# A decoder trunk on eight cores: feed-forward norms ahead of the barrier, two transposing banks, and a new order of small steps

## The diff under test

- Feed-forward: each half of a tile is transposed into a bank of its own (7 and 6) and waits for the copy of the same half of the tile before, not of the half before. The squares of all 17 tiles but one are taken by ACT in the attention stage, each behind its tile's last add, and so are the reciprocal roots by POOL; tiles 0 and 1 are scaled by DVE and tile 0 transposed ahead of the barrier. The first two chunks of w_up are loaded in the attention stage, into a place of their own.
- Attention: the squares of tiles 0 to 3, the scaling of tile 0 and the transposes of its first half move ahead of the barrier before the stage; a tile's two halves of transposes lie on either side of the first score. ACT empties all 16 halves of V·w_co, DVE none.
- Samples' mixer step and K, V: `lead` fixes the order of the first seven steps (PE and ACT "abbbaaa", DVE "aaabbba"; a is the samples' strand), the rest is merged as before.
- Mixer: the two gate products (4 columns each) go to partitions 0 and 32 of one bank and alternate in k, where one followed the other; the convolution's taps alternate between two channel blocks.

```diff
@@ -65,6 +65,13 @@
             ib += 1
+
+
+def lead(order, a, na, b, nb):
+
+    for c in order:
+        next(a if c == "a" else b)
+    merge(a, na - order.count("a"), b, nb - order.count("b"))
@@ -267,7 +274,8 @@
         mvT = sb("mvT", [128, 8, MEM], BF16, [mvT_at])
-        sqj = sb("sqj", [128, 2, D], BF16, [mvT_at + 4096])
+        sqj = sb("sqj", [128, D], BF16, [mvT_at + 4096])
+        sqf = sb("sqf", [128, 2, D], BF16, [mvT_at])
         mkT = sb("mkT", [128, 8, MEM], BF16, [hT_at])
@@ -294,20 +301,24 @@
         scT = sb("scT", [128, 2, R, 4], F32, pl)
+        nsta_at = pl[0]
+        nsta = sb("nsta", [128, 33, 2], F32, pl)
         assert pl[0] <= early_at
...
         aT = sb("aT", [128, 8, NP + R], BF16, pl)
-        Wup = sb("Wup", [128, 3, 8, 512], BF16, pl)
+        Wup = sb("Wup", [128, 3, 8, 512], BF16, [early_at])
         Wdn = sb("Wdn", [128, 3, 4, 1024], BF16, pl)
...
         yo = sb("yo", [128, 2, D], F32, pl)
+        assert pl[0] <= nsta_at
...
         PT = PS[:, 7, :].bitcast(BF16).rearrange("p (a b x) -> p a b x", a=2, b=4)
+        PF = [PS[:, 7 - i, :].bitcast(BF16)[:, 0:512].rearrange("p (b x) -> p b x", b=4) for i in range(2)]
         PSB = PS[:, 3:5, :].rearrange("p a (b x) -> p a b x", b=2)
@@ -441,13 +452,33 @@
             t = n % N_PER - N_ATT
-            return nsta[0:rows, t, :] if 0 <= t < 16 and n < DEPTH * N_PER else nst[0:rows, n % 8, :]
+            return nsta[0:rows, t, :] if 0 <= t < 33 and n < DEPTH * N_PER else nst[0:rows, n % 8, :]
+
+        SQ = list(range(4))
+        for it in range(18):
+            if it + 4 < 16:
+                SQ.append(it + 4)
+            if it >= 3:
+                SQ.append(16 + it - 3)
+        SQ += [32, 31]
+
+        def sq_at(n):
+
+            t = n % N_PER - N_ATT
+            if n >= DEPTH * N_PER or not -1 <= t < 33:
+                return n
+            return n + 4 if t < 0 else n - 1 if t < 4 else n - t + SQ.index(t)
...
             if 0 <= t < 16 and n < DEPTH * N_PER:
-                e.wait_ge(s_ss, n - 1)
-                junk = sqj[0:rows, t % 2, :]
+                if t > 0:
+                    e.wait_ge(s_ss, sq_at(n - 1) + 1)
+                junk = sqj[0:rows, :] if t >= 4 else hn[0:rows, (n - t) % 2, :]
+            elif 16 <= t < 33 and n < DEPTH * N_PER:
+                if t >= 18:
+                    e.wait_ge(s_ss, sq_at(n - 2) + 1)
+                junk = sqf[0:rows, t % 2, :] if t != 31 else rl[0:rows, 1, :].bitcast(BF16)
             else:
@@ -456,15 +487,15 @@
             ns = nslot(n, rows)
-            e.wait_ge(s_ss, n + 1)
+            e.wait_ge(s_ss, sq_at(n) + 1)
             e.tensor_scalar(out=ns[:, 1:2], in0=ns[:, 0:1], scalar1=1.0 / D, scalar2=EPS,
                             op0=ALU.mult, op1=ALU.add).then_inc(s_r0, 1)
-            e.wait_ge(s_r0, n + 1)
+            e.wait_ge(s_r0, sq_at(n) + 1)
             e.tensor_tensor(out=ns[:, 1:2], in0=ns[:, 1:2], in1=mhalf[0:rows, 0:1],
...
         def dve_scale(e, n, xin, rows):
-            e.wait_ge(s_rs, n + 1)
+            e.wait_ge(s_rs, sq_at(n) + 1)
             e.scalar_tensor_tensor(out=hn[0:rows, n % 2, :], in0=xin, scalar=nslot(n, rows)[:, 1:2], in1=gbc[0:rows, :],
@@ -524,11 +555,11 @@
             e.wait_ge(s_hT, 2 * (l * N_PER + N_MIX + GT * g + GT))
-            for q in range(2):
-                for k in range(8):
-                    if g == 0 and q == 0 and k == 0:
-                        e.wait_ge(s_win["g"], 16 * (l + 1))
-                    ins = e.matmul(ps[0:4, q * GW:(q + 1) * GW], lhsT=Win[:, k, 2048 + 4 * q:2052 + 4 * q], rhs=hx[:, k, :],
+            for k in range(8):
+                if g == 0 and k == 0:
+                    e.wait_ge(s_win["g"], 16 * (l + 1))
+                for q in range(2):
+                    ins = e.matmul(ps[32 * q:32 * q + 4, 0:GW], lhsT=Win[:, k, 2048 + 4 * q:2052 + 4 * q], rhs=hx[:, k, :],
                                    start=k == 0, stop=k == 7)
@@ -857,13 +888,14 @@
-            def conv(cc):
-                acc = cacc[:, cc, :]
+            def conv(c):
                 for jj in range(3):
-                    if jj > 0:
-                        e.wait_ge(s_cv, 12 * G + 3 * cc + jj)
-                    e.scalar_tensor_tensor(out=acc, in0=xmT[:, cc, jj:jj + GW], scalar=pcol[:, jj * 4 + cc:jj * 4 + cc + 1],
-                                           in1=acc, op0=ALU.mult, op1=ALU.add).then_inc(s_cv, 1)
+                    for cc in (2 * c, 2 * c + 1):
+                        acc = cacc[:, cc, :]
+                        if jj > 0:
+                            e.wait_ge(s_cv, 12 * G + 6 * c + 2 * jj - 1 + cc % 2)
+                        e.scalar_tensor_tensor(out=acc, in0=xmT[:, cc, jj:jj + GW], scalar=pcol[:, jj * 4 + cc:jj * 4 + cc + 1],
+                                               in1=acc, op0=ALU.mult, op1=ALU.add).then_inc(s_cv, 1)
@@ -882,11 +914,9 @@
             conv(0)
+            yield
+            emptied(RX + 1)
             conv(1)
-            yield
-            emptied(RX + 1)
-            conv(2)
-            conv(3)
             yield
@@ -1231,6 +1261,7 @@
             pe_transpose(e, l * N_PER + N_ATTS, R)
+            pe_transpose(e, l * N_PER + N_ATT, 128, (0,))
             yield
@@ -1404,6 +1435,8 @@
             dve_scale(e, l * N_PER + N_ATTS, xS[:, :], R)
+            e.wait_ge(s_ss, sq_at(l * N_PER + N_ATT + 3) + 1)
+            dve_scale(e, l * N_PER + N_ATT, xP[:, 0, :], 128)
             yield
@@ -1416,6 +1449,8 @@
             e.dma_start(out=Wco[:], in_=I["w_co"][l].rearrange("(k p) n -> p k n", p=128)).then_inc(s_wco, 16)
+            for t in range(4):
+                pool_rstd(e, l * N_PER + N_ATT + t, 128)
             e.wait_ge(SDVE.sem, SDVE.at(l, "hss"))
@@ -1599,6 +1634,9 @@
                                  func=AF.Copy, scale=SC).then_inc(s_mev[b], 1)
+                if q in (14, 16, 18, 20):
+                    t = (q - 14) // 2
+                    act_sumsq(e, l * N_PER + N_ATT + t, xP[:, t, :], 128)
                 yield
@@ -1675,14 +1713,16 @@
-            pe_transpose(e, n, 128)
+            pe_transpose(e, n, 128, (1,))
             yield
...
                     if t < 15:
-                        pe_transpose(e, n + t + 1, 128)
+                        pe_transpose(e, n + t + 1, 128, (0,))
                     score(t, 0)
                     yield
+                    if t < 15:
+                        pe_transpose(e, n + t + 1, 128, (1,))
                     score(t, 1)
@@ -1759,10 +1799,10 @@
-            def spread(t):
+            def spread(t, halves=(0, 1)):
                 if t >= 2:
                     e.wait_ge(s_sc, 2 * (16 * l + t - 1))
-                act_copy_out(e, n + t, hxT[:, t % 2], 128)
+                act_copy_out(e, n + t, hxT[:, t % 2], 128, halves)
@@ -1771,16 +1811,16 @@
-            for t in range(4):
-                square(t)
             spread(0)
...
                     if t < 15:
-                        spread(t + 1)
+                        spread(t + 1, (0,))
                     exp(t, 0)
                     yield
+                    if t < 15:
+                        spread(t + 1, (1,))
                     exp(t, 1)
@@ -1792,19 +1832,27 @@
                     yield
+                if t + 4 < 16:
+                    square(t + 4)
+                if t >= 3:
+                    if t == 3:
+                        e.wait_ge(s_bfull, 16 * (l + 1))
+                    e.wait_ge(s_oa, 2 * (16 * l + t - 2))
+                    act_sumsq(e, l * N_PER + N_FFN + t - 3, xP[:, t - 3, :], 128)
                 if t < 2:
-                    square(t + 4)
                     for q in range(8):
-                        i = 16 * l + 8 * t + q
-                        if i % 2 == 0:
-                            e.wait_ge(s_bfull, i + 1)
-                            e.activation(out=Bw[:, (8 * t + q) // 2, 0:512], in_=PS[:, 5, :], func=AF.Copy).then_inc(s_bev[0], 1)
+                        i, hf = 16 * l + 8 * t + q, q % 2
+                        e.wait_ge(s_bfull, i + 1)
+                        e.activation(out=Bw[:, (8 * t + q) // 2, hf * 512:(hf + 1) * 512], in_=PS[:, 5 + hf, :],
+                                     func=AF.Copy).then_inc(s_bev[hf], 1)
                         yield
                 else:
-                    if t + 4 < 16:
-                        square(t + 4)
                     yield
                     yield
+
+        def act_att_end(e, l):
+            e.wait_ge(ADVE.sem, ADVE.at(l, "co1"))
+            act_sumsq(e, l * N_PER + N_FFN + 16, xS[:, :], R)
@@ -1882,13 +1929,13 @@
                     for q in range(8):
-                        i = 16 * l + 8 * t + q
-                        if i % 2 == 1:
-                            e.wait_ge(s_bfull, i + 1)
-                            e.tensor_copy(out=Bw[:, (8 * t + q) // 2, 512:1024], in_=PS[:, 6, :]).then_inc(s_bev[1], 1)
                         yield
...
                     for hf in range(2):
```

(101 more changed lines are left out.)

## The computation

```python
D_MODEL = 1024; BATCH = 8; SEQ = 2048; DEPTH = 2; DEC_BATCH = 128; DEC_SEQ = 1
MEM_TOKENS = 256; XA_HEADS = 4; XA_HEAD_DIM = 256; D_FF = 4096

def _mem_kv(mem, g_mem, w_ck, w_cv):
    mn = _rmsnorm(mem, g_mem)
    return (mn @ w_ck).reshape(...), (mn @ w_cv).reshape(...)

def _layer(x, mem_k, mem_v, conv_buf, C0, n0, m0, lw):
    proj = _rmsnorm(x, g_mix) @ w_in
    z_gm, xm, o_pre, ig_pre, fg_pre = jnp.split(proj, [c0, c1, c2, c3], axis=-1)
    y_gm, v_gm = _chunk_gmlp(z_gm, gm_v_g, gm_ws, gm_bs)
    x_ext = jnp.concatenate([conv_buf, xm], axis=1)
    conv_act = jax.nn.silu(_causal_conv(x_ext, ml_conv_w, ml_conv_b, S))      # 4 taps
    ...                                                                      # q, k, v, gates
    hc, C, n, m = _mlstm(q, k, v, ig, lf, C0, n0, m0)
    hc = _rmsnorm(hc, ml_out_g)
    y_ml = jax.nn.sigmoid(o_pre) * (hc + ml_skip * conv_act)
    x = x + jnp.concatenate([y_gm, y_ml], axis=-1) @ w_out
    hq = _rmsnorm(x, g_xa) @ w_cq
    p = jax.nn.softmax(einsum('bshd,bmhd->bhsm', hq, mem_k) * XA_HEAD_DIM ** -0.5)
    x = x + einsum('bhsm,bmhd->bshd', p, mem_v) @ w_co
    x = x + jnp.square(jax.nn.relu(_rmsnorm(x, g_ffn) @ w_up)) @ w_down
    return x, v_gm, new_buf, C, n, m
```

## The kernel as it stood

| | |
|---|---|
| measured times, us | 2434.67 median of 3 (2433.61 to 2475.03) |
| the profiled execution, time and span, us | 2435.42 and 2433.5 |
| PE, busy us (share) | 1985.7 (82%) |
| PE weight load | 1063.4 (44%) |
| DVE | 1091.2 (45%) |
| ACT | 906.5 (37%) |
| POOL | 631.4 (26%) |
| chain that ended last | PE 59%, DVE 15%, DMA 8%, issue 7%, ACT 6%, POOL 3% |
| core spans, us | 2412.6 to 2433.5 |

### One profiled run, no edit

The page is one execution under the profiler, slowest core; times in us unless marked ns, Lnnn a source line. Parts: engine busy times, 40 slices in busy tenths (PEclk is TensorE's granted clock), DMA queues, the critical chain, the costliest instruction groups (busy, mean ns, idle before and its releaser), DMA issues.

```text
span 2433.5 us, 37885 instructions; the slowest of 8 cores (2412.6 to 2433.5 us)
## 1 busy us (share of the span) xinstructions
PE 1985.7 (82%) x12578; PEld 1063.4 (44%) x12578; DVE 1091.2 (45%) x2516; ACT 906.5 (37%) x2014; POOL 631.4 (26%) x918
## 2 busy tenths in 40 slices
PE   3698884557886999999968898665689689999998
PEld 2465552323333544545435565432234344545453
DVE  2577763438634121221236877643694323030306
ACT  2565652334436211112126766423354450303033
POOL 3233331010004323323223333301000250506052
PEclk9799986768998999999988999877799799999999
DMA  9300037647546121211070000585665620404013
GB/s 204 63 2 1 1 71 133 160 145 238 185 141 105 21 53 18 53 18 18 1 103 18 1 1 1 105 152 161 203 213 199 124 42 1 70 1 70 1 18 139
DMA packets 120775, 198.13 MB, mean 81 GB/s; under 512 B 11110, under 2 KB 73510, under 8 KB 120588
## 3 DMA queue, kind: packets, MB, share of 16 engines
q0 software_dynamic: 49120, 63.74, 16.9%
q1 hardware_dynamic: 69164, 127.79, 16.6%
q10 hardware_dynamic: 2304, 4.20, 0.5%
HBM read 237.54 MB, written 22.04 MB: 107 GB/s over the span
## 4 chain that ended last, share of the span: by engine, by line
PE 59%; DVE 15%; DMA 8%; issue 7%; ACT 6%; POOL 3%; another core or an unknown queue 1%; DVEq 0%; ACTq 0%; SPq 0%; POOLq 0%
PE PS L2025 19%; PE PS L2010 17%; PE PS L690 5%; PE PS L1633 3%; PE PS L1659 3%; DVE KV L1908 3%; DVE cacc L865 3%; DVE hn L468 2%; DMA Win<-w_in 2%; DMA mk_o<-kvo 2%; PE PS L478 2%; PE PS L543 1%; PE PS L531 1%; PE PS L1733 1%; ACT hn L455 1%
## 5 line engine op out<-in xcount | busy, mean ns | idle before, releaser
L2025 PE MATMUL PS<-Wdn,aT 128*128 128x512 bf16 (+1 forms) x2176 | 471.7, 379 | 14.8 <-POOL aT L2135 14.8
L2084 DVE TENSOR_TENSOR xP<-PS,xP 128x512 f32<-128x512 f32 x256 | 176.9, 691 | 680.7 <-PE PS L2025 680.7
L2010 PE MATMUL PS<-hfT,Wup 128*128 128x416 bf16 (+1 forms) x2560 | 457.9, 340 | 1.8 <-ACT hfT L485 1.8
L2051 ACT ACTIVATE rl<-PS 128x416 f32<-128x416 f32 (+1 forms) x320 | 164.5, 514 | 633.5 <-PE PS L2010 630.0
L2010 PEld LDWEIGHTS PS<-hfT,Wup 128*128 128x128 bf16 x2560 | 249.9, 98 | 198.9 <-issue 9.6
L2025 PEld LDWEIGHTS PS<-Wdn,aT 128*128 128x128 bf16 (+1 forms) x2176 | 210.7, 97 | 275.0 <-issue 21.1
L2135 POOL TENSOR_TENSOR aT<-rl 128x416 bf16<-128x416 f32 (+1 forms) x320 | 281.1, 879 | 154.4 <-ACT rl L2051 154.0
L478 PE MATMUL PS<-identb,hn 128*128 128x128 bf16 (+1 forms) x848 | 90.6, 236 | 155.0 <-DVE hn L468 70.7
L478 PEld LDWEIGHTS PS<-identb,hn 128*128 128x128 bf16 (+1 forms) x848 | 59.8, 104 | 197.5 <-issue 192.6
L690 PE MATMUL PS<-Wout,hT 128*128 128x512 bf16 x512 | 142.0, 430 | 0.0
L1633 PE MATMUL PS<-Aw,hxT 128*128 128x512 bf16 x512 | 128.1, 404 | 1.5 <-DVE Pm L1926 1.5
(11 more groups left out here) (318 smaller groups left out, 2704.0 us busy)
## 6 DMA issues: line engine op xcount, KB each, us to landing
KV<-ck SPq DMA_DIRECT2D x32, 1024.0 KB, 7.8
KV<-cv SPq DMA_DIRECT2D x32, 1024.0 KB, 5.4
qb<-hqd SPq DMA_DIRECT2D x32, 512.0 KB, 5.4
Wup<-w_up POOLq DMA_DIRECT2D x16, 1024.0 KB, 10.1
Wdn<-w_down POOLq DMA_DIRECT2D x16, 1024.0 KB, 18.2
xP<-xp SPq DMA_DIRECT2D x8, 1024.0 KB, 18.8
Win<-w_in POOLq DMA_DIRECT2D x8, 1024.0 KB, 29.4
y_p<-yo SPq DMA_DIRECT2D x16, 512.0 KB, 2.6
```

What stands on the lines that cost most here:

```text
L2010: ins = e.matmul(ps[:, 0:t1 - t0], lhsT=Wup[:, c % 3, kk, fc * 128:(fc + 1) * 128], rhs=hfT[:, kk, t0:t1], start=kk == 0, stop=kk == 7)
L2025: ins = e.matmul(ps[0:rows, :], lhsT=aT[:, fc, j * 128:j * 128 + rows], rhs=Wdn[:, (2 * fq + fc // 4) % 3, fc % 4, hf * 512:(hf + 1) * 512 ...
L2051: e.activation(out=rl[:, q % 2, 0:t1 - t0], in_=PS[:, i % 6, 0:t1 - t0], func=AF.Relu).then_inc(s_ff[i % 6], 1)
L2084: e.tensor_tensor(out=xv, in0=PS[0:ffn_rows(j), i % 6, :], in1=xv, op=ALU.add).then_inc(s_ff[i % 6], 1)
```

## Forecast, written ahead of the run

PE was taken to do most of the work but wait at the stages' seams. Terms of 52 + 42 + 20 gave 114 us; 105 were taken off for returning transfer waits: 2330 us, range 2290 to 2370.

## Timing with the edit

Run time went down by 4.6%.

The changed kernel is faster: its time over the time of the kernel before is 0.9544, 95% interval [0.9523, 0.9564]. On the median of before, 2434.67 us, that is 2324 us. The changed kernel's runs took 2318.28 and 2325.64, and 2537.85 to 2576.94 in three in which one die (cores 0 to 3 or 4 to 7) had a lower granted clock; the ratio is of runs without that. The forecast was 2330 (2290 to 2370).

A forecast was written before the change was run, and what follows sets the result against it.

The forecast's parts named there:

- The first chunk: Feed-forward, first chunk of w_up: ACT loses a square for each tile, PE gets nearly full; 13 us less a layer.
- The start of the feed-forward: Last attention product to first of w_up: 21 us of serial tile work falls to about 7; 13 us less a layer.
- Attention's start: Start of the attention stage: with tile 0 ready beforehand, 4 us less a layer.
- DVE in early attention: Early attention is DVE's, 98.2 busy of 120 us; eight evictions fewer a layer give about 7 us.
- The samples' step with K and V: Samples' q, k, v wait behind ACT's 18.9 us store; going first brings state updates forward, 10 us a layer.
- The mixer: Alternating halves the gates' products, 10 us counted of up to 17, and hides the taps' waits, 10 on the path.
- The rival to a slower kernel: ACT's extra work delays attention's scores, w_up's early loads compete with caches: 35 us a layer, 2500 us; slower 0.02.

## Looking back

### Why the forecast held, and where its reasons did not

The forecast was 2330 us, 105 less than before, and the measured ratio gives about 2324. That the total held is in part luck. Three terms were too small by 20 us together (both stretches at the head of the feed-forward and attention's start), two were too large by 17 (the samples' step and the mixer), and two rested on the wrong reason. The forecast had no term for the second bank, which turned out the largest single part of the change.

**The main cause.** 67.6 of the 118 us by which the mean span fell come from the head of the feed-forward, and most of that from the second bank: each half of a transposed tile has its own and no longer waits for ACT's copy of the half before. "The first chunk" is the stretch from the first product of w_up to the first of w_down. With both halves in one bank again and all else as changed, 40.3 us came back: 32.0 in the first chunk of w_up (65.4 / 65.7 to 82.2 / 80.9 us) and 8.3 between the barrier and its first product (4.8 / 4.9 to 9.0 / 9.1). The timeline of the kernel before shows the step:

```profile
753.46 1.05 ACT L455 ACTIVATE hn<-xP 128x1024 bf16<-128x1024 f32 x1
...
754.50 0.51 ACT L2051 ACTIVATE rl<-PS 128x416 f32<-128x416 f32 x1
...
754.68 0.38 PE L478 MATMUL PS<-identb,hn 128*128 128x128 bf16 x4 [0.41 <-DVE hn L468]
...
755.16 0.60 ACT L485 ACTIVATE hfT<-PS 128x512 bf16<-128x512 bf16 x1 [0.16 <-PE PS L478]
...
755.90 0.38 PE L478 MATMUL PS<-identb,hn 128*128 128x128 bf16 x4 [0.84 <-ACT hfT L485]
...
756.12 1.57 PE L2010 MATMUL PS<-hfT,Wup 128*128 128x416 bf16 x8
...
757.83 0.38 PE L478 MATMUL PS<-identb,hn 128*128 128x128 bf16 x4
```

From the first half's transposes at 754.68 to the next tile's at 757.83 is 3.15 us, and 0.84 of it is PE standing for ACT's copy of the first half. Over the whole first chunk PE stands 10.8 to 11.0 us a core for these copies, and 1.9 to 2.3 for tiles that DVE has not scaled yet. In the changed kernel:

```profile
706.43 0.61 PE L2052 MATMUL PS<-identb,hn 128*128 128x128 bf16 x8
...
706.69 0.52 ACT L2119 ACTIVATE rl<-PS 128x416 f32<-128x416 f32 x1 [0.36 <-PE PS L2084]
...
706.88 1.57 PE L2084 MATMUL PS<-hfT,Wup 128*128 128x416 bf16 x8
707.10 1.08 ACT L2060 ACTIVATE hfT<-PS 128x512 bf16<-128x512 bf16 x2
...
708.28 0.50 PE L2052 MATMUL PS<-identb,hn 128*128 128x128 bf16 x6
```

Eight transposes follow each other in 0.61 us, ACT copies both halves under the products, and the step is 1.85 us. The Trainium skill, "PSUM — Partial Sum Buffer", in its section "PSUM bank collisions raise a hardware error", has two engines keep away from one bank in the same partitions at the same time, reads and writes alike; by that rule the wait in the one-bank form can't simply be dropped. In both kernels PE waits for ACT's copy before it writes that bank again; no run here leaves the wait out, so none shows a collision.

**The first chunk: 13 us a layer forecast, 18.8 measured, and the step that failed is its reason.** The forecast read ACT, 31.0 busy of 44 us, as the pace and counted the squares that leave it. ACT's work was one of two limits on the same step, and the shorter one; the longer was the wait between the halves. With one bank and no squares ACT was busy 20.8 of 42.5 us, and the stretch was nearly as long as before. With two banks and the squares put back on ACT the stretch took 71.3 us, 5.8 longer than in the changed kernel. With both undone it took 82.5, and with one bank alone 81.6. So the squares cost about 1 us beside the wait for the copy and 5.8 without it; moving them alone would have given little. 1.9 us a layer of the kernel before come from neither. It isn't more waiting: PE's idle times in the chunk add up to 15.4 us before and to 16.0 with both undone. A part is the granted clock, which fell to 1.2 GHz while PE stood behind the barrier and was still there when the chunk began: its mean over the chunk is 0.95 / 0.94 in the kernel before, 0.97 / 0.96 with both undone and 0.98 / 0.97 in the changed kernel. An estimate, the missing share times the length, gives 4.5, 3.1 and 1.8 us, so 1.4 of the 1.9. No run holds the clock apart, nor POOL's roots and loads, whose place also changed.

**The start of the feed-forward: 21 us to about 7 forecast, 13 less; measured 21.2 to 6.9.** The size was right (21 less 7 is 14; the forecast's sum took 13), but its reasons left out the bank. From the barrier to the first product it is 15.0 less; 0.7 of that comes back ahead of the barrier, where tile 0 is now transposed. The four tiles' serial chain is gone, and the trace of the kernel before shows a part of it that the forecast did not name:

```profile
724.94 1.06 ACT L455 ACTIVATE hn<-xP 128x1024 bf16<-128x1024 f32 x1 [9.70 <-DVEq L437]
725.35 2.71 POOL L2106 DMA_DIRECT2D Wup<-w_up  x3 [57.74 <-DVEq L437]
...
728.02 2.28 POOL L2110 DMA_DIRECT2D Wdn<-w_down  x3
730.38 0.19 POOL L460 TENSOR_SCALAR nst<-nst 128x1 f32<-128x1 f32 x1
...
731.38 1.28 DVE L468 SCALAR_TENSOR_TENSOR hn<-xP,nst,gbc 128x1024 bf16<-128x1024 f32 x1 [6.63 <-POOL nst L463]
```

The first square was done at 726.1, but POOL issued six loads until 730.3 before it made the root, and DVE waited 6.63 us. About 4 us of the stretch were issuing. Of the 15.0 saved, 4.1 are the second bank, by the run with one bank; the other 10.9 belong together to tile 0 being ready, the squares and roots made ahead and this order, and were not taken apart.

**Attention's start: 4 forecast, 6.1 measured.** Right in kind, too small. The first score comes 4.9 us behind the first K load instead of 11.1, since tile 0's square, root, scaling and half its transposes are done before.

**DVE in early attention: 7 us forecast for eight evictions fewer, 7.0 measured, but for another reason.** This step failed, and its size came out by luck. (Early attention is the stretch from the first score to the end of DVE's masks for the samples, late attention the rest up to the barrier.) DVE was indeed busy 98.2 of 120 us, and it was not the limit that a shorter DVE could move: with its evictions put back the stretch grew by 0.8 and 2.0 us in the two layers, a fifth of the 7. DVE's idle time before the samples' K scores, waiting for transfers, is 14.3 us over both layers in the kernel before, 23.8 in the changed one and 12.7 with the evictions back (slowest cores; over all cores 10.3 to 15.2, 20.8 to 27.5 and 10.6 to 14.2); the 11 us that it no longer spends on evictions it mostly waits. What shortened the stretch for the most part is something that the forecast left out, the split of a tile's two halves of transposes around the first score. With both halves ahead of the score again, early attention took 6.4 and 5.0 us longer and late attention 1.7 and 3.6, at nearly the granted clock of the changed kernel (0.89 to 0.91). It is the same wait as in the feed-forward, hidden by work between the halves instead of by a second bank.

**The samples' step with K and V: 10 a layer forecast, 5.1 measured.** With the old order put back the stage took 100.1 / 99.8 us against a mean of 97.7 over six profiled kernels with the new order and 102.1 / 100.3 in the kernel before, so the order itself seems worth 2 to 3 us, from one execution. By that mean the stage gained 3.5 us a layer; the 5.1 are of one good execution. The forecast read the row of 18.9 us as one store. The trace has two waits of ACT for stores of K in it, 10.4 and 6.2 us, with a copy between them. They are gone in the changed kernel, as forecast, but the state updates then wait for their own stores and loads, which take their place in the chain:

```profile
422.84 6.38 DMA C_s<-C0a
429.76 18.47 DMA C_s<-C0b
```

The term that was sized wrong is the part of ACT's wait that lay on the path. The rest is within the scatter of a stage in which single cores differ by 10 us.

**The mixer: 20 forecast, 12.4 measured.** The size of the work was read rightly: alternating took the gates' products from 36.5 to 19.9 us, and the taps with their idle time from 110.0 to 86.7. How much lay on the path was guessed at half, and that was too much; over five executions with the new mixer the gain is 11.4. The two undone apart gave 1.4 / 6.8 (gates) and 3.1 / 6.6 us (taps) in stages that scatter by 4 to 7. A part of the gates' 6.8 goes with a lower granted clock on four cores; the other four, compared with the same four elsewhere, give 3.1. Both runs were on another chip than the other edits. Which of the two made the gain stays open.

**The rival to a slower kernel did not come.** It held that ACT's extra work would delay the scores and w_up's early loads the caches. ACT has 28 squares a layer in attention instead of 16, so 12 more and not 17 (sixteen of the feed-forward's came, four of attention's left), and eight evictions more, and no stretch of attention is longer than before. PE stands for V caches where it had not, 3.6 us on the slowest core and 0 to 5.8 on the others. Whether w_up's earlier loads do that is not shown: with the transposes' split undone and the same loads it is 0 to 2.1.

### What to carry to other kernels

A buffer that two engines hand over in halves can cost its round trip on every step, as here: give each half its own bank, or put other work of the first engine between the halves, and look for the wait as idle time ahead of the second half. A busy engine is a limit only if the step follows when it gets lighter; two limits can lie on one step, and each undone alone tells which is longer. Read stages as means of all cores with their spread: one core's stage time moved by more than some of the changes.

### What the hardware showed that was not expected

- ACT's durations overlap by about 0.1 us: two copies of 128x512 shown as 0.60 each end within 1.08, and a step of relu, two copies and a square, 2.84 us by the durations of the changed kernel and of the kernel before (0.52, 1.08, 1.24), repeated every 2.39 in the run with two banks and the squares back. The sum of durations gave a pace too slow by 19%.
- Two products of 4 columns at partitions 0 and 32 that alternate still take 308 ns each in the mean, and 256 of them 19.9 us instead of 36.5. With the same destinations but one after the other in k they took 28.1 to 29.2 us (all eight cores), not 36.5: a part of the gain came without the alternation. Why was not tried.
